# Masks of the prompt attention as single-pass fp32r products in a hybrid decoder step

## What was changed

The identity and the two kinds of mask are copied once, by VectorE ahead of the first head, into a tile of type fp32r (`exact`), which lies in space that a small input no longer needs. The mask products of the prompt's attention read these copies, so that each is an fp32r product of one pass. The score products before and after them stay fp32. Both the identity and the diagonal mask's non-zero value go through the rounding to fp32r. The masks of the sample group are as before.

```diff
@@ buffers
         gT = sb("gT", [P, KT])
+        small_at = -(-nc.sbuf_base // 32) * 32
         small_in = sb("small_in", [CB, 3, P])
...
         hidcT = sb("hidcT", [P, 2, NSEQ * KVH * NCB])
+        exact = nc.alloc_sbuf_tensor_at("exact", [P, 2 * P + 2 * NCB], F32R, offset=small_at)
+        ident_r, pmask_r, cmask_r = exact[:, 0:P], exact[:, P:2 * P], exact[:, 2 * P:2 * P + 2 * NCB]
@@ VectorE, ahead of the prompt's attention
             dve.wait_ge(s.vc_ready, 1)
             dve.wait_ge(s.kc_ready, 1)
 
+
+            V.tensor_copy(ident_r, ident)
+            V.tensor_copy(pmask_r, c_("pmask")[:, P:2 * P])
+            V.tensor_copy(cmask_r, c_("cmask"))
@@ TensorE, scores
                         M(out, q_, kT[:, w, ds(kh, 1), 0:in_tile].rearrange("p a t -> p (a t)"), start=True, stop=False)
 
-                        M(out[:, tri:tri + P], ident, c_("pmask")[:, P:2 * P], start=False, stop=True)
+                        M(out[:, tri:tri + P], ident_r, pmask_r, start=False, stop=True)
                     out = ps[:, 2 * b, 2 * P + qt * NCB:2 * P + (qt + 1) * NCB]
                     M(out, q_, kcT[:, ds(kh * NCB + DB * KVH * NCB, NCB)], start=True, stop=False)
-                    ins = M(out, ident, c_("cmask")[:, qt * NCB:(qt + 1) * NCB], start=False, stop=True)
+                    ins = M(out, ident_r, cmask_r[:, qt * NCB:(qt + 1) * NCB], start=False, stop=True)
```

## The program it belongs to

```python
def cmp_attend(q, q_pos, kc, vc):
    nc = kc.shape[1]
    s = jnp.einsum('bqhgd,bnhd->bhgqn', q, kc).astype(jnp.float32) * SCALE
    valid = ((jnp.arange(nc) + 1) * CMP_BLOCK - 1)[None, :] <= q_pos[:, None]
    p = jax.nn.softmax(jnp.where(valid, s, NEG), axis=-1) * valid
    ...

def gathered_attend(q, q_pos, kg, vg, kpos):
    s = jnp.einsum('bqhgd,bhqld->bhgql', q, kg).astype(jnp.float32) * SCALE
    valid = (kpos <= q_pos[None, None, :, None])[:, :, None]
    p = jax.nn.softmax(jnp.where(valid, s, NEG), axis=-1)
    return jnp.einsum('bhgql,bhqld->bqhgd', p.astype(vg.dtype), vg)

def window_attend(q, q_pos, k, v, k_pos):
    s = jnp.einsum('bqhgd,blhd->bhgql', q, k).astype(jnp.float32) * SCALE
    d = q_pos[:, None] - k_pos[None, :]
    valid = (d >= 0) & (d < WINDOW) & (k_pos[None, :] >= 0)
    p = jax.nn.softmax(jnp.where(valid, s, NEG), axis=-1)
    return jnp.einsum('bhgql,blhd->bqhgd', p.astype(v.dtype), v)
```

## Baseline

| | |
|---|---|
| time, median of 3 runs | 2234.35 us (2232.66 to 2240.77) |
| profiled execution, its time and its span | 2230.23 us, 2228.6 us |
| TensorE busy over the span | 1968.7 us (88%) |
| VectorE, ScalarE busy over the span | 1206.4 us (54%), 904.3 us (41%) |
| TensorE in 465 to 490 us | 25.00 of 25.00 us busy, granted clock 1.00 |
| VectorE, ScalarE in 465 to 490 us | 17.30 us, 10.76 us |
| 128-column mask products (L1840) in 443 to 540 us | 128 records (two a product), mean 284 ns |
| 8-column mask products (L1843), the same | 64 records, mean 263 ns |
| VectorE copy of 128x256 within SBUF (L1280) | 274 ns |

### Profiler output for the unedited kernel

One profiled execution on the slowest core, in us unless ns is written; L12 is line 12 of the kernel. 1 busy time (PEld: TensorE's weight loads), 2 busy tenths in 40 slices (PEclk: granted clock), 3 DMA queues, 4 the chain that ended last, 5 costly groups with the idle time before them and its releaser, 6 DMA issues.

```text
span 2228.6 us, 32803 instructions
## 1 busy us (share of the span) xinstructions
PE 1968.7 (88%) x12519; PEld 1741.9 (78%) x12519; DVE 1206.4 (54%) x1254; ACT 904.3 (41%) x960; POOL 319.4 (14%) x254
## 2 busy tenths in 40 slices
PE   4998789799887999989999998974799999999991
PEld 4998579587443999989999998974577777777771
DVE  4342434465222346563335444335488888888874
ACT  3331023143112333233333333331477777777762
POOL 1000200100112100000000000001144444444330
PEclk8999899899898999999999999995899999999995
DMA  6455655400231744535555555553599999999984
GB/s 199 155 165 166 206 194 167 170 1 19 76 113 46 191 154 133 174 95 160 162 169 167 160 164 176 166 191 118 165 352 352 347 346 345 348 355 354 352 277 151
DMA packets 326745, 434.66 MB, mean 195 GB/s; under 512 B 17152, under 2 KB 304432, under 8 KB 314928
## 3 DMA queue, kind: packets, MB, share of 16 engines
q1 hardware_dynamic: 304096, 372.28, 51.1%
q0 software_dynamic: 14576, 47.05, 7.0%
q10 hardware_dynamic: 8000, 14.31, 2.0%
HBM read 432.37 MB, written 33.59 MB: 209 GB/s over the span
## 4 chain that ended last, share of the span: by engine, by line
PE 80%; DVE 8%; ACT 5%; issue 3%; DMA 3%; POOL 0%; ACTq 0%; SPq 0%; POOLq 0%; DVEq 0%
PE ps L1745 15%; PE ps L1747 15%; PE ps L1746 14%; PE ps L2067 7%; PE ps L2069 7%; PE ps L2068 7%; ACT split L955 3%; DVE split L1497 2%; PE ps L1955 2%; PE ps L1795 1%; PE ps L1926 1%; PE ps L1838 1%; PE ps L1695 1%; PE ps L1730 1%; PE ps L1956 1%
## 5 line engine op out<-in xcount | busy, mean ns | idle before, releaser
L1497 DVE TENSOR_TENSOR split<-mem,split 128x2048 fp32r<-128x2048 f32 x192 | 436.4, 2287 | 62.8 <-ACT split L955 62.6
L955 ACT CAST split<-mem 128x2048 fp32r<-128x2048 f32 x192 | 367.0, 1914 | 102.2 <-PE ps L2069 102.2
L1747 PE MATMUL ps<-h_hi,ring_lo 128*128 128x288 f32 x1024 | 305.3, 298 | 0.0
L1116 DVE TENSOR_TENSOR ring_lo<-mem,ring_hi 128x2048 fp32r<-128x2048 f32 x78 | 178.4, 2291 | 227.0 <-ACT ring_hi L721 225.2
L721 ACT CAST ring_hi<-mem 128x2048 fp32r<-128x2048 f32 x78 | 148.4, 1907 | 335.7 <-DMA mem<-in_w_in 258.4
L1747 PE MATMUL ps<-u_lo,ring_lo 128*128 128x288 f32 x896 | 267.6, 299 | 0.0
L2067 PE MATMUL ps<-split,xgT 128*128 128x512 f32 x512 | 201.4, 393 | 4.7 <-DVE xgT L1599 4.7
L2069 PE MATMUL ps<-split,xgT 128*128 128x512 f32 x512 | 200.8, 392 | 0.0
L2068 PE MATMUL ps<-split,xgT 128*128 128x512 f32 x512 | 200.7, 392 | 0.0
L1745 PE MATMUL ps<-u_lo,ring_hi 128*128 128x288 f32 x608 | 183.2, 301 | 14.4 <-DVE ring_lo L1116 11.5
L1747 PEld LDWEIGHTS ps<-h_hi,ring_lo 128*128 128x128 f32 x1024 | 194.6, 190 | 0.0
(11 more groups left out here) (363 smaller groups left out, 4188.0 us busy)
## 6 DMA issues: line engine op xcount, KB each, us to landing
mem<-in_w_in SPq DMA_DIRECT2D x104, 1024.0 KB, 5.2
mem<-in_w_gate SPq DMA_DIRECT2D x128, 512.0 KB, 6.0
mem<-in_w_up SPq DMA_DIRECT2D x128, 512.0 KB, 8.6
mem<-in_w_down SPq DMA_DIRECT2D x64, 1024.0 KB, 8.9
mem<-in_w_pa SPq DMA_DIRECT2D x16, 1024.0 KB, 5.3
mem<-in_w_pb SPq DMA_DIRECT2D x16, 1024.0 KB, 5.3
mem<-in_w_o SPq DMA_DIRECT2D x16, 1024.0 KB, 5.4
xt<-in_cache_k_cmp POOLq DMA_DIRECT2D x16, 256.0 KB, 3.8
```

The costliest lines, as they stand in the source:

```text
L955: nc.scalar.copy(split[slot][:, 0], staging[q]).then_inc(done, 1)
L1116: ins = V.tensor_tensor(ring_lo[:, u, k], ring[:, u, k], hi[:].bitcast(F32), ALU.subtract)
L1497: V.tensor_tensor(split[slot][:, 1], staging[q], split[slot][:, 0].bitcast(F32), ALU.subtract).then_inc(done, 1)
L1747: ins = M(out, ring_lo[:, u, k, cols], hi[:, x, :], start=False, stop=(x == KT - 1))
```

## Expected

The prediction took TensorE to bound the prompt attention, with VectorE and ScalarE setting the pace once masks shorten. 7.8 + 1.3 - 0.7 = 8.4 us off 2234.35 gave 2226 us, range 2220 to 2234.5.

## Timing with the edit

About level: a run takes 0.39% less time than it did.

The changed kernel takes 2226.24 us (median of 22 runs, 2221.81 to 2241.12), the kernel before 2236.88 us in the same comparison (22 runs, 2232.31 to 2241.27). The ratio is 0.9961 with a 95% interval of 0.9946 to 0.9975, so 8.7 us less (5.6 to 12.1). The means of the same runs, 2236.92 and 2228.16 us, lie as far apart (8.8 us), the medians 10.6 us: the changed kernel has a long upper tail, with 7 of its 22 runs above 2231 us.

What follows compares the result with a forecast made beforehand.

Steps and rivals of the forecast that it cites:

- TensorE is the bound here, and a pass costs the same whatever its columns: Prompt attention, about 443 to 541 us: TensorE's chain has no gap; a mask pass costs 0.11 us at full clock.
- The saving for each head: Six mask products of each prompt-attention head, one pass each at 0.06 to 0.11 us: TensorE saves 0.7 to 0.95 us.
- The cap by VectorE and ScalarE: Steady heads: the two-engine loop takes over at about 5.5 us, leaving 0.6 us for each of 13 heads, 7.8 us.
- The first head at low clock: First head's scores, weight loads 0.43 us apart: halving six masks gives 1.3 us with nothing to hide it.
- The three copies: New VectorE copies ahead of the staging of q, for which TensorE waits already: a cost of about 0.7 us.
- The other sides: Two rivals: few-column fp32r products stream four times slower or switching drains, 2235 us; or a looser two-engine loop, 2219 us.
- The other rival: VectorE and ScalarE's loop is looser than read, so the whole 0.95 us a head shows: 15 us, 2219 us.

## Looking back

### Why the prediction was right in its sum, and where its steps missed

The main cause: in the prompt's attention TensorE is the engine that is ready last, and each head's six mask products went from two passes to one. A steady head fell from 6.10 to 5.43 us, over 12 steady heads 8.05 us. The kernel as a whole fell by 8.7 us (ratio 0.9961, 0.9946 to 0.9975). The prediction said 2226 us, 8.4 us less than its 2234.35; measured were 2226.24 against 2236.88 us. That the time itself was met within 0.3 us is partly luck: the three runs it started from lay 2.5 us below the later median, and by the medians the fall is 10.6 us.

- **TensorE is the bound here, and a pass costs the same whatever its columns.** The first half is right: the score and mask products follow each other without a gap in the chain of waits. The second is right for 8 and 128 columns: with only the two 8-column masks of a head in one pass the pace fell to 5.88 us, 0.22 of the full 0.67 us for two of six masks, and the weight loads start 0.11 us apart behind either kind of mask. "Whatever its columns" is too wide: the 256-column score products held the chain for 0.43 us and more in their two passes. The Trainium skill, page "TensorE: Matmul & The Clock Gate", section "Back-to-back issue gap", gives the gap of an isolated product by its number of columns and says that in a stream of weight loads and products both set the spacing. The trace agrees in so far as columns are not all: here 8 columns cost as much as 128, so columns alone don't price a mask.
- **The saving for each head.** Forecast as 0.7 to 0.95 us of TensorE's time, from a pass of 0.06 to 0.11 us. It is 0.67 us, at the low edge: six masks at 0.11 us each. The 0.06 us rested on a 288-column fp32r product of 0.13 us, less for fewer columns. The single record does take 0.06 us in places, but the fp32 product behind it gives the rest back (0.27 instead of 0.22 us, 0.17 instead of 0.12).
- **The cap by VectorE and ScalarE.** This step missed. The prediction held that their loop of maxima, exponentials and weighing would take over at about 5.5 us and let only 0.6 us a head through, for 13 heads, 7.8 us. With no mask products at all the pace was 5.27 us in the middle heads and 5.11 in the first and last. There VectorE waited 0.74 us for ScalarE's exponentials in a steady head; in the changed kernel it weighs without that wait, after a wait of 0.34 us for TensorE's transposes. So the limit of the loop is there, but at 5.43 us TensorE still decides, and all of its 0.67 us showed in the pace. The prediction counted only the idle time before the maxima as waiting for TensorE; in the kernel before VectorE also waited for the transposes ahead of weighing, 0.22 us in one steady head. That the loop can go faster could have been read there: the first three intervals between heads took 5.11, 5.11 and 5.29 us. The two errors nearly cancel, which is luck: 8.05 us measured over 12 intervals against 13 x 0.6 = 7.8.
- **The first head at low clock.** Forecast 1.3 us. From the first score product to the first maxima it went from 6.14 to 4.87 us, 1.27 less. Right.
- **The three copies.** Forecast 0.7 us; the first score product came 0.61 us later after the last rotation of q (2.57 to 3.18 us). With the copies alone the kernel took 1.0002 of before (0.9993 to 1.0012), so this cost is below what the runs can tell. Right in size, by the trace.
- **The other sides.** That an fp32r product of few columns streams so slowly that nothing is saved did not happen. The other rival, a looser loop that lets the full 0.95 us a head show, was right about the loop and wrong about the size: all that TensorE saved showed, but that was 0.67 us.
- **What the prediction lacked: the clock.** It took the first heads' low clock as given. In both profiles of the changed kernel the granted clock stayed at 0.50 for 22 and 28 us past the first score product, against about 7 us before, and the first three intervals took 20.16 and 22.15 us instead of 15.51. That is 4.7 and 6.6 us given back in those executions, and the reason why one of them was 1.2 us longer than before. The terms that both traces support, 8.05 + 1.27 - 0.61 us, come to the same 8.7 us as the ratio, but they leave this loss out; how often an execution has it was not measured, so that agreement proves nothing about the first heads.
- **What goes with the low stretch.** With the first four heads back on fp32 masks and the others single-pass, the clock rose after 4 us (with one dip of about 3 us later), and the times lay within 1.9 us (5 runs, median 2226.06 us). With single-pass masks in the first four heads alone, the low stretch was 35 us long, the times reached 2247.03 us, and the ratio was 1.0011 (0.9997 to 1.0026). Kernels with single-pass masks in the first heads spread over 19.3, 13.5 and 15.4 us (22, 10 and 12 runs), the one without any mask products over 7.0 us (4 runs), and those with at least the four 128-column masks there in fp32, over 9.0 us or less (up to 25 runs).

How sure the last point is: that single-pass masks in the first heads bring the wide spread is shown by adding them there alone (12 runs against 17 of before). That taking them away removes it rests on five runs, which could by chance have missed the slower ones. How the masks do it is open. The three profiles with the long stretch also came to the attention later (first score product at 448 to 450 us, against 443 to 447), since the granted clock of 200 to 300 us was 0.80 to 0.81 in them and 0.85 to 0.86 in the five others, in code that is the same in all. Whether such an execution only meets the shortened masks at a bad moment, or how the kernel's products set the clock at all, no run here tells. On the mean it matters little for this change: the ratios with and without single-pass masks in the first heads are 0.9961 and 0.996.

### What to carry to other kernels

A small product that is wedged between others can cost as much at 8 columns as at 128 (here 0.11 us a pass): count its passes, and make it a single-pass one where its values allow it, 8-column ones as well. To forecast how much of the saving arrives, look in the profile for a stretch in which another engine already sets the pace, here the first heads at 5.11 to 5.29 us, and take that as the cap, rather than adding up one interval of the steady state. Leave the start of a stage that begins at half clock out of such a change, or try it apart: with it in the first four heads alone the median did not fall (2238.55 us against 2234.76) and the times spread over 15.4 us instead of 7.1.

### What the runs showed of the hardware

TensorE can be almost fully busy and stay at 1.2 GHz: busy for 34.41 of 35 us at a granted clock of 0.50, in an execution with single-pass masks in the first heads. The Trainium skill, page "TensorE: Matmul & The Clock Gate", section "What's actually happening", ties the rate to how busy the array was just before. Read by the busy share of the profile's rows, which rests on modelled ends, this stretch does not fit it, and the measurement decides; what the chip counts as busy among such short fp32 and fp32r products was not measured.

An fp32 mask product here leaves two records of 0.11 us in the chain at full clock, an fp32r one a single record, and the two kinds can alternate product by product, in one sum in PSUM, at no cost beyond about 0.05 us on the fp32 product that follows.

A record of an fp32 product is not one of an fp32r product with the same columns: 256 columns took about 0.22 us a record in fp32 (0.43 us for two), 288 columns 0.13 us in fp32r, so a column costs about twice as much. By that an fp32r mask of 128 columns would take 0.06 us, an estimate. What it saved, 0.11 of 0.22 us, is set by something that 8 and 128 columns share. The starts of the weight loads, 0.11 us apart in both cases, point to the load of the 128x128 identity; no run varied it.
